# Decode-sample attention in pairs: two samples in the two column halves of the TensorE array, pages as 2 KB rows

## The chip, the cores and the metric

The kernel runs on one core of one Trainium2 chip. The metric is the device time of one execution in microseconds (us). The core has five engines that work side by side: TensorE (PE, with its weight loads listed as PEld), VectorE (DVE), ScalarE (ACT), GpSimd (POOL) and SyncE (SP), which here only reads page numbers and issues DMAs.

## The reference, cut to what matters

One inference step of a two-layer decoder for a prompt of 256 tokens and 8 decode samples of 4 tokens each. Layer 0 is a recurrent (RG-LRU) mixer, layer 1 is latent attention; each is followed by a PEER expert mixer over 16384 experts. What the change touches is the attention of layer 1 for the samples: every sample has 1024 cached positions in 8 pages, which a page table names.

```python
def mla_attend(q_lat, q_rope, segments, w_uv):
    scores = []
    for c, kr, mask in segments:
        s = (jnp.einsum('bqhc,bkc->bhqk', q_lat, c, preferred_element_type=jnp.float32)
             + jnp.einsum('bqhr,bkr->bhqk', q_rope, kr, preferred_element_type=jnp.float32)) * SOFTMAX_SCALE
        if mask is not None:
            s = jnp.where(mask, s, NEG_INF)
        scores.append(s)
    p = jax.nn.softmax(jnp.concatenate(scores, axis=-1), axis=-1)
    ...
        o_lat.append(jnp.einsum('bhqk,bkc->bqhc', p[..., off:off + tk].astype(c.dtype), c))
    ...
    return jnp.einsum('bqhc,chv->bqhv', sum(o_lat), w_uv)
```

For a sample, `c` is the cached latent (1024 x 256) and the 32 new positions of all samples under a mask, `kr` the rotary key (width 32). There are 16 heads, so 16 heads x 4 tokens make 64 queries in each sample.

## The kernel before, in words

Everything is float32. The tokens (256 prompt and 32 sample tokens, 288 in all) lie along the free dimension. Weights come as a stream of 592 tiles of 512 KB into four slots `raw` (L287). Most of the time goes to the two expert mixers (`experts`, one after each layer). Between them lies the attention of layer 1: projections, 32 prompt items (two blocks of 128 queries by 16 heads: `p_scores`, `p_turn`, `p_values`), then the 8 samples, then `v_up` (L644) and the output projection `w_o`.

For a sample `b` the engines do this. PE, in `s_scores(b)`: the 64 queries of the sample are the weights (64 columns of the array, output partitions 0 to 63), the cached keys stream through: two halves of 512 positions, each three matmuls (two 128-row chunks of the latent, then the rotary part on 32 rows: L601), and a small one over the 32 new positions (L604). PE transposes the probabilities into `ps[6]` and `ps[7]` (`s_turn(b)`, L617, L618), ACT copies them to `PTS` (L955, L956), PE multiplies them with the cached latent (`s_values(b)`, L626, L627), ACT copies the result to `OS` (L962), PE transposes it at the next turn (L612), ACT copies it to `OL` (L952). PE's own order is `s_scores(b+1)`, `s_turn(b)`, `s_values(b)`.

SP loads the pages. For each sample it reads 8 page numbers into registers (`page_numbers`, L303: a load, a register operation and an assertion each), and issues 8 DMAs of 192 KB for the transposed keys (`pkeys`, rows of 1.5 KB: 256 words of latent and 128 words of rotary key padded with zeros from 32 to 128 partitions) and 8 DMAs of 128 KB for the latent as it lies in the cache (`plat`, rows of 1 KB), both in `load_pages` (L299). There are two buffers of each. The keys of sample b+2 wait for the scores of sample b, its latent for the values of sample b: two separate waits. PE's waits in `s_scores` and `s_values` are separate too (`keys_in`, `lat_in`). After the pages SP goes on with the `w_o` tiles (L287).

The first pages are loaded during the prompt attention. POOL gathers the sample queries into `QLS` and `QRP` (L1329, L1331) and then waits for the second expert mixer.

Of the kernel before, what the change touches and what calls it, by code (L numbers as in the profile page):

```python
# [27 lines left out]
ALU = mybir.AluOpType  # L28
ACT = mybir.ActivationFunctionType
AX_X = mybir.AxisListType.X  # L30

P = 128
# [6 lines left out]
NPAGES = PAST // PAGE  # L39
NPOOL = 80  # L40
# [59 lines left out]
def build(nc, a, o):  # L100
    with ExitStack() as ctx:
# [105 lines left out]
        smask = at("smask", 25024, [HEADS * DS, DB, NSAMP])  # L207
        CR = at("CR", 30000, [P, LC, TOK])
        QLS = at("QLS", 25600, [P, LC, DB, HEADS * DS])
        QRP = at("QRP", 26624, [ROPE, DB, HEADS * DS])  # L210
# [4 lines left out]
        PTS = at("PTS", 29952, [P, NPAGES + 1, HEADS * DS])  # L215
        PS = [at(f"PS{b}", HL + 1024 + 1088 * b, [HEADS * DS, PAST + NSAMP]) for b in range(2)]
        OS = at("OS", HL, [HEADS * DS, LAT])

        PKW = LAT + PAGE  # L220
        plat = [at(f"plat{b}", 30976 + b * NPAGES * LAT, [P, NPAGES, LAT]) for b in range(2)]
        pkeys = [at(f"pkeys{b}", 30976 + NPAGES * (2 * LAT + b * PKW), [P, NPAGES, PKW]) for b in range(2)]
# [13 lines left out]
        keys_in = [sem("keys_in0"), sem("keys_in1")]  # L236
        lat_in = [sem("lat_in0"), sem("lat_in1")]
        os_ready = sem("os_ready")
# [18 lines left out]
        gate_ready = sem("gate_ready")  # L257
# [23 lines left out]
        def _(sp):  # L281
# [8 lines left out]
            for phase, count in PHASES:  # L290
                t0 = FIRST[phase]
                if phase == "w_o":
# [3 lines left out]

                    def load_pages(numbers, dst, cols, loaded):
                        for j, pg in enumerate(numbers):
                            sp.dma_start(dst[:, j, :], a["pool"][bass.ds(pg, 1), :, cols].rearrange("a p f -> (a p) f"))\  # L299
                                .then_inc(loaded, 16)  # L300
# [34 lines left out]
        def _(pe):  # L335
# [252 lines left out]
            def s_scores(b):  # L588
                bk = 3 * (b % 2)
                pe.wait_ge(keys_in[b % 2], 16 * NPAGES * (b // 2 + 1))  # L590
                if b >= 2:
                    pe.wait_ge(p_exp, 32 + b - 1)
                else:
                    pe.wait_ge(ol_ready, 33)
                q = [QLS[:, c, b, :] for c in range(LC)] + [QRP[:, b, :]]
                for half in range(2):
                    pg = slice(4 * half, 4 * half + 4)
                    keys = [pkeys[b % 2][:, pg, c * PAGE:(c + 1) * PAGE] for c in range(LC)]
                    keys.append(pkeys[b % 2][0:ROPE, pg, LAT:])
                    for k in range(3):  # L600
                        pe.matmul(ps[bk + half][0:64, :], q[k], keys[k], start=k == 0, stop=k == 2)  # L601
                keys = [CT[:, c, SEQ:TOK] for c in range(LC)] + [KR[:, SEQ:TOK]]
                for k in range(3):
                    mm = pe.matmul(ps[bk + 2][0:64, 0:NSAMP], q[k], keys[k], start=k == 0, stop=k == 2)  # L604
                mm.then_inc(sc_done, 1)

            def s_turn(b):

                if b >= 1:
                    pe.wait_ge(os_ready, b)  # L610
                    for c in range(LC):
                        mm = pe.transpose(ps[7][:, LAT + 64 * c:LAT + 64 * c + 64], OS[:, c * P:(c + 1) * P],  # L612
                                          ident[0:64, 0:64])
                if b < DB:
                    pe.wait_ge(p_ready, 32 + b + 1)
                    for j in range(NPAGES):
                        pe.transpose(ps[6][:, 64 * j:64 * j + 64], PS[b % 2][:, j * P:(j + 1) * P], ident[0:64, 0:64])  # L617
                    mm = pe.transpose(ps[7][0:NSAMP, 448:512], PS[b % 2][:, PAST:PAST + NSAMP], ident[0:64, 0:64])  # L618
                mm.then_inc(pt_done, 1)

            def s_values(b):
                pe.wait_ge(lat_in[b % 2], 16 * NPAGES * (b // 2 + 1))
                pe.wait_ge(pt_ready, 32 + b + 1)
                out = ps[7][0:64, 0:LAT]
                for j in range(NPAGES):
                    pe.matmul(out, PTS[:, j, :], plat[b % 2][:, j, :], start=j == 0, stop=False)  # L626
                pe.matmul(out, PTS[0:NSAMP, NPAGES, :], CN[0:NSAMP, 2, :], start=False, stop=True).then_inc(pv_done, 1)  # L627

            s_scores(0)
            for b in range(DB + 1):  # L630
                if b + 1 < DB:
                    s_scores(b + 1)
                s_turn(b)
                if b < DB:
                    s_values(b)

            pe.wait_ge(ol_ready, 32 + 2)
# [16 lines left out]
        def _(act):  # L654
# [226 lines left out]
            act.wait_ge(cnt_done, 1)  # L881
            for nb, (n0, rows) in enumerate(BLOCKS):
# [55 lines left out]
            def s_exp(b):  # L938
                bk = 3 * (b % 2)
                act.wait_ge(nm_ready, 32 + b + 1)  # L940
                st = stat[0:64, b % 2, :]
                for k in range(2):
                    act.activation(PS[b % 2][:, 512 * k:512 * k + 512], ps[bk + k][0:64, :], ACT.Exp,  # L943
                                   bias=st[:, 1:2], scale=SCALE, accum_out=st[:, 2 + k:3 + k])
                act.activation(PS[b % 2][:, PAST:], PS[b % 2][:, PAST:], ACT.Exp, bias=st[:, 1:2], scale=SCALE,  # L945
                               accum_out=st[:, 4:5]).then_inc(p_exp, 1)

            def s_turn(b):
                act.wait_ge(pt_done, 32 + b + 1)
                if b >= 1:  # L950
                    n0 = SEQ + DS * (b - 1)
                    ins = act.activation(OL[:, :, :, n0:n0 + DS], ps[7][:, LAT:LAT + P].rearrange(  # L952
                        "p (c h t) -> p c h t", c=LC, t=DS), ACT.Copy)
                if b < DB:
                    act.activation(PTS[:, 0:NPAGES, :], ps[6][:].rearrange("p (j q) -> p j q", q=64), ACT.Copy)  # L955
                    act.activation(PTS[0:NSAMP, NPAGES, :], ps[7][0:NSAMP, 448:512], ACT.Copy).then_inc(pt_ready, 1)  # L956
                else:
                    ins.then_inc(ol_ready, 1)

            def s_out(b):  # L960
                act.wait_ge(pv_done, 32 + b + 1)
                act.activation(OS[:], ps[7][0:64, 0:LAT], ACT.Copy).then_inc(os_ready, 1)  # L962

            s_exp(0)
            for b in range(DB + 1):
                s_turn(b)
                if b + 1 < DB:
                    s_exp(b + 1)
                if b < DB:
                    s_out(b)  # L970
# [515 lines left out]
```

## Time and profile before

| what | value |
|---|---|
| median of 3 runs | 2691.4 us (2690.96 to 2692.49) |
| span of the profiled execution | 2687.5 us |
| PE busy | 2446.1 us, 91% |
| DVE, ACT, POOL busy | 50%, 44%, 38% |
| DMA | 341.73 MB, mean 127 GB/s |
| 8 samples (1417.4 to 1529.9 us) | 112.5 us, PE busy 103.1 us |
| `v_up` (1529.9 to 1538.4 us) | 8.5 us |

Times within the execution are us from the start of its span. PEclk is the granted clock of TensorE as a share of 2.4 GHz; 0.5 is its lower level of 1.2 GHz. The span is the time between the first and the last instruction; 3.9 us lie between it and the median of the runs.

### The profile page before, as it was taken

The page shows a single profiled execution, that of the slowest core. Times are in us where ns is not written, and L with a number is a line of the kernel's source. Part 1 is how long each engine was busy: PE and PEld are TensorE (multiplying, and loading weights), DVE is VectorE, ACT ScalarE, POOL GpSimd, SP SyncE. Part 2 cuts the span into 40 slices and gives each one's busy share as a digit, 9 for nine tenths or more (in the row PEclk, how much of TensorE's full clock was granted, in tenths as well). Part 3 has the DMA queues.
Part 4 walks back from the last instruction along what each step waited for, and adds up shares of the span by engine and source line. Part 5 has one row for each costly group of instructions (what it writes and reads, how often), then busy time and mean ns, then how long its engine had stood idle before and what let it go on. Part 6 is the DMA issues. An engine that isn't in the chain of part 4 may idle for free.

```text
span 2687.5 us, 49513 instructions
## 1 busy us (share of the span) xinstructions
PE 2446.1 (91%) x16250; PEld 2273.9 (85%) x16250; DVE 1337.0 (50%) x3215; ACT 1189.5 (44%) x2395; POOL 1013.1 (38%) x788
## 2 busy tenths in 40 slices
PE   7989999997668999998899989999999667999998
PEld 5789999997568999996674479999998557999997
DVE  4219960006995555554152125990001997555555
ACT  3344444544544444442252235444454544444444
POOL 0068888786550000000000036998877553000000
PEclk9999999998668999998999899999999777999999
DMA  3343444441003444443224444444443001444443
GB/s 135 128 142 137 156 154 164 159 164 63 0 0 124 165 164 164 164 164 132 69 79 141 133 141 134 148 156 159 164 162 133 0 0 49 167 165 166 164 164 111
DMA packets 107473, 341.73 MB, mean 127 GB/s; under 512 B 12466, under 2 KB 30610, under 8 KB 106514
## 3 DMA queue, kind: packets, MB, share of 16 engines
q1 hardware_dynamic: 103968, 333.76, 36.8%
q10 hardware_dynamic: 3442, 7.19, 0.8%
q8 instruction: 32, 0.52, 0.1%
q14 instruction: 31, 0.25, 0.0%
HBM read 338.65 MB, written 1.66 MB: 127 GB/s over the span
## 4 chain that ended last, share of the span: by engine, by line
PE 29%; issue 14%; DVE 4%; POOL 4%; DVEq 1%; ACT 0%; POOLq 0%; DMA 0%; ACTq 0%
PE ps L476 15%; POOL lo L1338 4%; PE ps L397 4%; PE ps L399 4%; PE ps L398 4%; DVE ohj L1095 3%; PE ps L530 1%; DVE HB L1103 1%; PE ps L371 1%; DVEq L1095 0%; PE ps L346 0%; PE ps L458 0%; DVE RT L991 0%; DVE X L995 0%; DMA QR<-QRC 0%
## 5 line engine op out<-in xcount | busy, mean ns | idle before, releaser
L1338 POOL TENSOR_TENSOR lo<-raw,hi 128x512 fp32r<-128x512 f32 x576 | 798.5, 1394 | 529.0 <-ACT hi L693 528.6
L693 ACT ACTIVATE hi<-raw 128x512 fp32r<-128x512 f32 x1088 | 655.1, 625 | 483.3 <-PE ps L399 483.3
L397 PE MATMUL ps<-XH,hi 128*128 128x288 f32 x2304 | 687.2, 298 | 35.8 <-POOL lo L1338 18.8
L398 PE MATMUL ps<-XL,hi 128*128 128x288 f32 x2304 | 681.6, 296 | 0.0
L399 PE MATMUL ps<-XH,lo 128*128 128x288 f32 x2304 | 679.4, 295 | 0.0
L476 PE MATMUL ps<-WH,hi 128*128 128x288 f32 x2048 | 605.3, 296 | 9.7 <-DVE lo L1133 9.7
L476 PE MATMUL ps<-WH,lo 128*128 128x288 f32 x2048 | 605.9, 296 | 0.0
L476 PE MATMUL ps<-WL,hi 128*128 128x288 f32 x2048 | 605.4, 296 | 0.0
L397 PEld LDWEIGHTS ps<-XH,hi 128*128 128x128 f32 x2304 | 433.5, 188 | 42.2 <-POOL lo L1338 24.5
L399 PEld LDWEIGHTS ps<-XH,lo 128*128 128x128 f32 x2304 | 435.7, 189 | 0.0
L398 PEld LDWEIGHTS ps<-XL,hi 128*128 128x128 f32 x2304 | 434.5, 189 | 0.1
L476 PEld LDWEIGHTS ps<-WH,hi 128*128 128x128 f32 x2048 | 386.5, 189 | 10.3 <-DVE lo L1133 10.3
L476 PEld LDWEIGHTS ps<-WL,hi 128*128 128x128 f32 x2048 | 386.4, 189 | 0.0
L476 PEld LDWEIGHTS ps<-WH,lo 128*128 128x128 f32 x2048 | 386.4, 189 | 0.0
L458 PE MATMUL ps<-ohj,ohi 128*128 128x128 f32 x1152 | 242.4, 386 | 128.0 <-DVE ohj L1095 115.3
L458 PEld LDWEIGHTS ps<-ohj,ohi 128*128 128x128 f32 x1152 | 217.5, 286 | 152.8 <-issue 149.6
L1095 DVE TENSOR_SCALAR ohj<-iota,JT,GT 128x128 f32<-128x128 f32 x576 | 262.2, 520 | 149.5 <-ACT HB L720 149.5
L1133 DVE TENSOR_TENSOR lo<-raw,hi 128x512 fp32r<-128x512 f32 x512 | 329.4, 684 | 0.0
L1132 DVE TENSOR_TENSOR WL<-HB,WH 128x288 fp32r<-128x288 f32 x256 | 117.5, 459 | 398.2 <-ACT hi L693 398.2
L802 ACT ACTIVATE WH<-HB 128x288 fp32r x256 | 113.7, 444 | 438.5 <-PE ps L476 434.5
L1347 POOL TENSOR_TENSOR ohi<-iota,IT 128x512 f32<-128x512 f32 x144 | 151.9, 1057 | 157.6 <-PE ps L458 147.4
L1329 POOL COPY QLS<-QL 128x512 f32<-128x512 f32 x2 | 1.2, 614 | 527.8 <-ACT QL L903 527.8
(219 smaller groups left out, 2070.3 us busy)
## 6 DMA issues: line engine op xcount, KB each, us to landing
raw<-in_stream SPq DMA_DIRECT2D x592, 512.0 KB, 3.3
pkeys<-in_pool SPq DMA_DIRECT2D x64, 192.0 KB, 3.2
plat<-in_pool SPq DMA_DIRECT2D x64, 128.0 KB, 2.3
SK<-in_sk ACTq DMA_DIRECT2D x2, 1024.0 KB, 6.2
X<-in_x SPq DMA_DIRECT2D x1, 1152.0 KB, 5.4
out_y<-X SPq DMA_DIRECT2D x1, 1152.0 KB, 4.2
wg<-in_wg ACTq DMA_DIRECT2D x1, 1024.0 KB, 10.3
wuk<-in_wuk ACTq DMA_DIRECT2D x1, 1024.0 KB
```

The source lines that it names most:

```text
L397: pe.matmul(ps[s][:, 0:TOK], h, XH[:, c, :], start=c == 0, stop=False)
L398: pe.matmul(ps[s][:, 0:TOK], h, XL[:, c, :], start=False, stop=False)
L399: mm = pe.matmul(ps[s][:, 0:TOK], r, XH[:, c, :], start=False, stop=c == DC - 1)
L458: mm = pe.matmul(ps[u][:, t * P:(t + 1) * P], ohi[u][:, t, :], ohj[u][:, t, :], start=True, stop=True)
L476: mm = pe.matmul(ps[c][:, 0:TOK], x[k % 4][:, w], y[s % 2][:], start=first and n == 0, stop=last and n == 2, skip_group_check=True)
L693: act.activation(hi[k % 4][:], raw[s][:, half * HALF:(half + 1) * HALF], ACT.Copy)\
L802: act.activation(WH[s % 2][:], at_chunk(HB, i * SLOTS + s), ACT.Copy)
L1095: ins = dve.tensor_scalar(ohj[u][:, t, :], iota[:], JT[:, bass.ds(n, 1)], GT[:, bass.ds(n, 1)], ALU.is_equal, ALU.mult)
L1132: dve.tensor_tensor(WL[s % 2][:], hbr, WH[s % 2][:].bitcast(F32), ALU.subtract)
L1133: dve.tensor_tensor(lo[k % 4][:], raw[s][:, half * HALF:(half + 1) * HALF], hi[k % 4][:].bitcast(F32), ALU.subtract).then_inc(lo_ready, 1)
L1338: pool.tensor_tensor(lo[k % 4][:], raw[k // 2][:, half], hi[k % 4][:].bitcast(F32), ALU.subtract)\
L1347: pool.tensor_tensor(ohi[u][:], iota[:].unsqueeze(1).broadcast_to([P, 4, P]), IT[:, bass.ds(i * 16 + 4 * u, 4)].unsqueeze(2).broadcast_to( ...
```

## The change

Samples are taken in four pairs (`PAIRS`). The even sample of a pair uses columns 0 to 63 of the array and writes partitions 0 to 63, the odd one columns 64 to 127 and partitions 64 to 127; their matmuls alternate in program order. The softmax works on 128 partitions. The probabilities of a pair are transposed as 128 x 128 blocks into two banks. The rotary parts stand on 128 rows, with zeros that POOL writes (`pkr`, `KRZ`, `QRP`, the tail of `PTS`). A page's latent comes once as rows of 2 KB (cached and transposed side by side), and its rotary key as a second DMA of 32 rows of 512 B. There are two sets of pair buffers. The second set lies over `QL` and `QR`, which the prompt attention still reads. Core of the diff, SP first:

```diff
+                    sp.wait_ge(pkr_zero, 1)
...
                     coming = page_numbers(0)
                     for b in range(DB):
                         numbers = coming
-                        if b >= 2:
-                            sp.wait_ge(sc_done, 32 + b - 1)
-                        load_pages(numbers, pkeys[b % 2], slice(LAT, LAT + PKW), keys_in[b % 2])
+                        q, half = b // 2 % 2, b % 2
+                        if b == 2:
+                            sp.wait_ge(sc_done, 32)
+                            sp.wait_ge(qs_ready, 1)
+                            sp.wait_ge(pkr_zero, 2)
+                        if b >= 4 and half == 0:
+                            sp.wait_ge(pv_done, 32 + b // 2 - 1)
+                        for j, pg in enumerate(numbers):
+                            sp.dma_start(page[q][half][:, j, :], a["pool"][bass.ds(pg, 1)].rearrange("a p f -> (a p) f"))\
+                                .then_inc(page_in[q], 16)
+                            sp.dma_start(pkr[q][half][0:ROPE, j, :], a["kpool"][bass.ds(pg, 1)].rearrange("a p f -> (a p) f"))\
+                                .then_inc(page_in[q], 16)
                         if b + 1 < DB:
                             coming = page_numbers(b + 1)
-                        if b >= 2:
-                            sp.wait_ge(pv_done, 32 + b - 1)
-                        load_pages(numbers, plat[b % 2], slice(0, LAT), lat_in[b % 2])
```

PE:

```diff
+            def s_scores(p):
+                bk = 3 * (p % 2)
+                pe.wait_ge(page_in[p % 2], 16 * 4 * NPAGES * (p // 2 + 1))
+                if p >= 2:
+                    pe.wait_ge(pt_ready, 32 + p - 1)
...
+                    for k in range(3):
+                        for b in range(2):
...
+                            pe.matmul(ps[bk + half][64 * b:64 * b + 64, :], q[b][k], keys, start=k == 0, stop=k == 2)
...
+            def s_turn_out(p):
+                pe.wait_ge(os_ready, p + 1)
...
+            def s_turn(p):
+                pe.wait_ge(p_ready, 32 + p + 1)
+                if p:
+                    pe.wait_ge(ol_ready, 33 + p)
+                for j in range(NPAGES):
+                    pe.transpose(ps[6 + j // 4][:, (j % 4) * P:(j % 4 + 1) * P], PS[p % 2][:, j * P:(j + 1) * P], ident[:])
...
+            def s_values(p):
+                pe.wait_ge(pt_ready, 32 + p + 1)
+                for j in range(NPAGES + 1):
+                    for b in range(2):
...
             s_scores(0)
+            for p in range(PAIRS + 1):
+                if p + 1 < PAIRS:
+                    s_scores(p + 1)
+                if p:
+                    s_turn_out(p - 1)
+                if p < PAIRS:
+                    s_turn(p)
+                    s_values(p)
```

POOL:

```diff
+                    pool.wait_ge(x_ready, DC)
+                    pool.memset(CN[:, 2, :], 0.0)
+                    for b in range(2):
+                        ins = pool.memset(pkr[0][b][:], 0.0)
+                    ins.then_inc(pkr_zero, 1)
+                    pool.wait_ge(kr_ready, 1)
+                    pool.memset(KRZ[:], 0.0).then_inc(krz, 1)
...
+                    pool.wait_ge(p_ready, 32)
+                    pool.wait_ge(pt_done, 32)
+                    pool.memset(PTS[:, NPAGES, :], 0.0).then_inc(pts_zero, 1)
+                    pool.wait_ge(sc_done, 32)
+                    pool.wait_ge(qs_ready, 1)
+                    for b in range(2):
+                        ins = pool.memset(pkr[1][b][:], 0.0)
+                    ins.then_inc(pkr_zero, 1)
```

ACT and DVE do for a pair what they did for a sample, on 128 partitions; ACT copies `PTS` in two pieces of 128 x 512 and the output in `s_turn_out` in two of 128 x 128.

## Rows read from the trace of the kernel before

**Rows 1.** The page: span, and busy time of the engines (part 1).
```profile
span 2687.5 us, 49513 instructions
PE 2446.1 (91%) x16250; PEld 2273.9 (85%) x16250; DVE 1337.0 (50%) x3215; ACT 1189.5 (44%) x2395; POOL 1013.1 (38%) x788
```

**Rows 2.** Busy time by stretch: the eight samples; the header names the columns.
```profile
core 0: us, PE busy (x) PEld busy (x) DVE busy (x) ACT busy (x) POOL busy (x), PEclk, DMA share, GB/s
1417.40:1529.90 112.50, 103.09 (x376) 44.06 (x376) 23.47 (x73) 23.92 (x80) 0.00 (x0) 0.88 0.51 159
```

**Rows 3.** Waits of PE from 1417.4 to 1530 us: total, times, longest.
```profile
PE ps L626 <- ACT PTS L956: 8.1, 8, 1.0
```

**Rows 4.** Timeline of PE, one sample: start, duration, engine, line, operation, count, idle before.
```profile
1449.84 1.93 PE L601 MATMUL ps<-pkeys,QLS 128*64 128x512 f32 x4
...
1455.56 0.42 PE L604 MATMUL ps<-CT,QLS 128*64 128x32 f32 x4
...
1456.13 0.33 PE L612 MATMUL ps<-ident,OS 64*128 64x64 f32 x2
...
1456.30 0.67 PE L617 MATMUL ps<-ident,PS 64*128 64x64 f32 x8
...
1458.06 5.28 PE L626 MATMUL ps<-plat,PTS 128*64 128x256 f32 x16 [1.03 <-ACT PTS L956]
...
1463.84 1.93 PE L601 MATMUL ps<-pkeys,QLS 128*64 128x512 f32 x4
```

**Rows 5.** Timeline of SP's DMA issues: start, duration of the group, count.
```profile
1350.83 4.03 SPq L299 DMA_DIRECT2D pkeys<-in_pool  x8
1359.44 5.12 SPq L299 DMA_DIRECT2D plat<-in_pool  x8
1364.77 4.01 SPq L299 DMA_DIRECT2D pkeys<-in_pool  x8
...
1450.07 3.82 SPq L299 DMA_DIRECT2D plat<-in_pool  x8
```

**Rows 6.** Line L299 alone: durations ns min/median/max, first and last start; landing.
```profile
L299 SPq DMA_DIRECT2D pkeys<-in_pool x64: 332/333/371, 1350.8 to 1500.0; - x64
L299 SPq DMA_DIRECT2D plat<-in_pool x64: 328/333/1184, 1359.4 to 1508.8; - x64
...
DMA to landing us min/median/max: 1.9/2.7/5.6
```

**Rows 7.** Timeline of the last prompt item, and POOL's nearest operation (busy us, mean ns).
```profile
1414.73 0.38 PE L563 MATMUL ps<-ident,PP 128*128 128x128 f32 x2
...
L1329 POOL COPY QLS<-QL 128x512 f32<-128x512 f32 x2 | 1.2, 614 | 527.8 <-ACT QL L903 527.8
```

**Rows 8.** Timelines: two column halves in use (v_up), and the whole array.
```profile
1529.94 7.52 PEld L644 LDWEIGHTS ps<-OL,wuv 128*64 128x64 f32 x64 [0.51 <-ACT OL L952]
1529.95 8.03 PE L644 MATMUL ps<-OL,wuv 128*64 128x288 f32 x64 [0.37 <-ACT OL L952]
...
1267.71 16.95 PE L371 MATMUL ps<-XN,raw 128*128 128x288 f32 x64
```

**Rows 9.** Timeline: the values of the first sample, and of the last.
```profile
1431.65 3.64 PE L626 MATMUL ps<-plat,PTS 128*64 128x256 f32 x16 [0.87 <-ACT PTS L956]
...
1528.14 0.64 PE L627 MATMUL ps<-CN,PTS 32*64 32x256 f32 x2
```

**Rows 10.** Busy time by stretch (columns as in Rows 2): PE idle, and PE after it.
```profile
1260.10:1265.60 5.50, 0.04 (x1) 0.00 (x0) 4.91 (x13) 0.53 (x2) 0.00 (x0) 0.80 0.28 97
1265.70:1270.20 4.50, 4.50 (x10) 3.21 (x11) 1.74 (x2) 0.59 (x2) 0.00 (x0) 0.50 0.00 0
```

**Rows 11.** Busy time by stretch: DMA share and GB/s with SP issuing `w_o` tiles back to back.
```profile
1509.00:1512.00 3.00, 3.00 (x20) 1.29 (x19) 0.45 (x2) 0.00 (x0) 0.00 (x0) 1.00 0.89 273
```

**Rows 12.** Timeline of ACT at one turn of a sample.
```profile
1457.06 0.28 ACT L952 ACTIVATE OL<-ps 128x128 f32<-128x128 f32 x1 [6.74 <-PE ps L618]
1457.24 0.59 ACT L955 ACTIVATE PTS<-ps 128x512 f32<-128x512 f32 x1
```

More of the change, by code:

```diff
@@ L39 @@
 NPAGES = PAST // PAGE
+PAIRS = DB // 2
 NPOOL = 80
@@ L596, in s_scores @@
                 for half in range(2):
                     pg = slice(4 * half, 4 * half + 4)
-                    keys = [pkeys[b % 2][:, pg, c * PAGE:(c + 1) * PAGE] for c in range(LC)]
-                    keys.append(pkeys[b % 2][0:ROPE, pg, LAT:])
                     for k in range(3):
-                        pe.matmul(ps[bk + half][0:64, :], q[k], keys[k], start=k == 0, stop=k == 2)
-                keys = [CT[:, c, SEQ:TOK] for c in range(LC)] + [KR[:, SEQ:TOK]]
+                        for b in range(2):
+                            keys = page[p % 2][b][:, pg, LAT + k * PAGE:LAT + (k + 1) * PAGE] if k < LC else \
+                                pkr[p % 2][b][:, pg, :]
+                            pe.matmul(ps[bk + half][64 * b:64 * b + 64, :], q[b][k], keys, start=k == 0, stop=k == 2)
@@ L603, in s_scores @@
+                keys = [CT[:, c, SEQ:TOK] for c in range(LC)] + [KRZ[:]]
                 for k in range(3):
-                    mm = pe.matmul(ps[bk + 2][0:64, 0:NSAMP], q[k], keys[k], start=k == 0, stop=k == 2)
+                    for b in range(2):
+                        mm = pe.matmul(ps[bk + 2][64 * b:64 * b + 64, 0:NSAMP], q[b][k], keys[k], start=k == 0, stop=k == 2)
                 mm.then_inc(sc_done, 1)
[L607 to L618, printed above, removed]
-                mm.then_inc(pt_done, 1)
@@ L621, in s_values @@
[L621 to L627, printed above, removed]
-            s_scores(0)
[L630 to L635, printed above, removed]
@@ new lines, in s_values @@
+            def s_values(p):
+                pe.wait_ge(pt_ready, 32 + p + 1)
+                for j in range(NPAGES + 1):
+                    for b in range(2):
+                        val = page[p % 2][b][:, j, 0:LAT] if j < NPAGES else CN[:, 2, :]
+                        mm = pe.matmul(ps[6][64 * b:64 * b + 64, 0:LAT], PTS[:, j, 64 * b:64 * b + 64], val,
+                                       start=j == 0, stop=j == NPAGES)
+                mm.then_inc(pv_done, 1)
+            s_scores(0)
@@ L960, in s_out, with s_turn @@
[L960 to L970, printed above, removed]
+            def s_turn(p):
+                act.wait_ge(pt_done, 32 + p + 1)
+                if p == 0:
+                    act.wait_ge(pts_zero, 1)
+                for h in range(2):
+                    act.activation(PTS[:, 4 * h:4 * h + 4, :], ps[6 + h][:].rearrange("p (j q) -> p j q", q=P), ACT.Copy)
+                act.activation(PTS[0:NSAMP, NPAGES, :], ps[3 * (p % 2) + 2][0:NSAMP, P:2 * P], ACT.Copy).then_inc(pt_ready, 1)
@@ L971, in _ @@
+            s_exp(0)
+            for p in range(PAIRS + 1):
+                if p < PAIRS:
+                    if p:
+                        s_turn_out(p - 1)
+                    s_turn(p)
+                    if p + 1 < PAIRS:
+                        s_exp(p + 1)
+                    s_out(p)
+                else:
+                    s_turn_out(p - 1)
             for k in range(HEADS // 2):
@@ L1324, in _ @@
                 if l == 1:
+                    pool.wait_ge(x_ready, DC)
+                    pool.memset(CN[:, 2, :], 0.0)
+                    for b in range(2):
+                        ins = pool.memset(pkr[0][b][:], 0.0)
+                    ins.then_inc(pkr_zero, 1)
+                    pool.wait_ge(kr_ready, 1)
+                    pool.memset(KRZ[:], 0.0).then_inc(krz, 1)
+                    pool.wait_ge(krz, 1)
+                    pool.tensor_copy(KRZ[0:ROPE, :], KR[:, SEQ:TOK])
                     pool.wait_ge(proj_evac, EVAC["q_lat"] + 32)
+                    link(pool.memset(QRP[:], 0.0))
                     pool.wait_ge(qr_in, 16 * 4)
```

114 lines of the change are left out of this document (58 added, 56 removed).

## The prediction

> **What bounds the kernel now.** I read the page first: TensorE is busy 2446.1 of 2687.5 us [rows 1]; almost all of that is the two expert mixers, which the change leaves alone. Then the stretches: the eight samples take 112.5 us, from 1417.4 to 1529.9, with PE busy for 103.1 of them, DVE and ACT for some 24 each, and the DMA share at 0.51 [rows 2]. So PE sets this stage. The waits say the same: all PE waits for in it is the copy of the transposed probabilities, 8 times about 1.0 us [rows 3]; the other waits of PE in the stage are under 1 us each and none is for a page. The timeline shows the pattern: from one start of scores to the next 14.0 us (1449.84 to 1463.84); scores 6.3 us up to the transposes at 1456.13, turn and wait 1.9 us, values from 1458.06 to the next scores 5.8 us [rows 4]. Seven such rounds, and a last one, are the stage.
>
> Then the queue that could come next. SP issues 8 page DMAs in 4.0 us [rows 5], 333 ns of it in each DMA instruction whether that moves 192 or 128 KB [rows 6]; the rest is register work. (4.01 - 0.33) / 7 = 0.525 us from one to the next (the group at 1364.77). Between the start of the first keys and of the first latent lie 8.61 us (1350.83 to 1359.44); less 8 x 0.525 this leaves 4.4 us, which is the reading of the next 8 page numbers. For one sample SP therefore needs 4.2 + 4.4 + 4.2 = 12.8 us of a 14.0 us round. It isn't late today only because it is spread over the round: the keys for sample b+2 go out once scores b are done, during values; its latent once values b are done, during scores (latent at 1450.07, 0.2 us into the next scores) [rows 5].
>
> **The change, step by step.** (1) *Column halves.* The trace shows what two halves give: in `v_up`, which writes partitions 0 to 63 and 64 to 127 in turn, 64 matmul instructions of 288 columns take 8.03 us, 0.125 us each by the total and 0.122 if the tail of the last one (some 0.2 us) is taken off, against 16.95 / 64 = 0.265 with the whole array [rows 8]. So two halves run side by side. Scaled by columns an instruction costs 0.122 x 512 / 288 = 0.216 us in the scores and 0.108 in the values. Scores of a pair: 2 halves x 3 chunks x 2 samples x 2 instructions = 24 x 0.216 = 5.2 us, and 12 small ones 0.8 us (6 take 0.57 from 1455.56 to 1456.13 [rows 4]; between 0.6 and 1.1 for 12). S = 6.0 us, against 2 x 6.3. Values: 9 x 2 x 2 = 36 x 0.108 = 3.9 us, against 2 x (3.64 + 0.5) = 8.3 at full clock [rows 9]. The rope on 128 rows is within these numbers: it costs no column and removes two changes of shape in each sample.
>
> The Trainium skill (TensorE: Matmul & The Clock Gate, "Part 3: Packing small matmuls") speaks against this: a weight load is to overlap a running matmul only when its row group differs, and two column halves have the same one. By that rule every load of 0.13 us would stand in the open and a pair would cost some 8 us more. The trace disagrees: in `v_up` PEld is busy for 7.52 of the same 8.03 us [rows 8].
>
> (2) *Turn.* Nine transposes of 128 x 128: between 0.7 us (as the 64-wide ones, 8 in 0.67 [rows 4]) and 2.0 (9 x 0.22, from 2 in 0.38 to 0.44 [rows 7]); I take 1.1. ACT then copies two pieces of 0.59 and one of 0.20 instead of 0.28 + 0.59 [rows 12] and the small one: PE's wait of 1.03 becomes 1.4. New is `s_turn_out`: two transposes, and the turn behind them waits for two copies of 0.28: 1.0 us.
>
> (3) *Softmax on 128 partitions.* The same number of instructions for twice the samples; it is hidden, before and after.
>
> (4) *The loads.* This is where the time goes. Both samples of a pair, keys and latent, now hang on one semaphore and one wait. Queued on SP for a pair: 16 DMAs (8 pages, 8 rope), 8 page numbers, 16 DMAs. The rope DMA moves only 16 KB, but the instruction takes 333 ns for either size seen, so it is priced like the others; bounds are nothing and 0.525. Issue: 16 x 0.525 + 4.4 + 15 x 0.525 = 20.7 us to the last start, and 2.7 us from an issue to its landing (1.9 to 5.6) [rows 6], with 0.3 for the release: L = 23.7 us. The data do not set it: a group of 16 carries 2.23 MB in 8.4 us, 265 GB/s, just under what the trace reaches while SP issues back to back (273 GB/s at a share of 0.89 [rows 11]).
>
> When may a load start? Set 1 (pair 1) lies over QL and QR: it waits for the last prompt scores, and for POOL's zeroing, which itself waits for the last prompt transposes, 1415.1 [rows 7]. POOL then clears 128 x 128 and twice 128 x 1024. The trace has no memset of that size: between nothing and 1.2 us for each 128 x 1024 (a copy of 128 x 512 takes 0.61 [rows 7]); the copy is nearest, so I take 1.9 us in all. SP is released at 1417.2. Pair 2 waits for the values of pair 0, pair 3 for those of pair 1.
>
> And who waits for the load? PE's order is scores(p+1), turn(p), values(p). So PE stands at scores(p+1) with turn(p) and values(p) queued behind it, though their data are there. And the buffers of pair p+2 come free only with values(p), after scores(p+1). PE has then nothing to do but scores(p+2): each of the last three loads is exposed whole but for the first, which covers scores(0). The round is L + scores + turn + values, no overlap.
>
> (5) *Clock.* After an idle time of 5.5 us PE ran 4.5 us at 0.50, its level of 1.2 GHz [rows 10]. After 17 to 24 us without work each scores starts so: between 0 and 3.4 us more; I take 2.0. The stage of today has a mean clock of 0.88 [rows 2]: 0.24 of it, 27 us, at the lower level, 3.4 us a sample, and half of that, 1.7 us, lost. I take 1.0 for each values, between 0 and 1.7.
>
> (6) *Rest of the moved work.* Zeroing set 0, `CN` and `KRZ` on POOL lies beside projections, POOL being idle there; QRP's memset adds 0.6 us before `qs_ready`, needed only at 1417. Cover gone, each would cost under 3 us. The `w_o` tiles are issued some 21 us after values(1), long before they are read. Nothing.
>
> **Sum.** Scores(0) begins at 1417.4 as now and is hidden. Pair 1 is in at 1417.2 + 23.7 = 1440.9. Round 0: 8.0 (scores 1 with its slow start) + 1.1 + 1.4 + 3.9 + 1.0 = 15.4, values(0) end at 1456.3. Load 23.7, 1480.0; round 1 with `s_turn_out` 16.4, 1496.4. Load, 1520.1; round 2, 1536.5. Last turn and values: 1.0 + 1.1 + 1.4 + 3.9 + 0.8 = 8.2, 1544.7. From the last values to `v_up` 1.2 us now (1528.7 [rows 9] to 1529.95 [rows 8]), 1.6 with two copies: 1546.3. Against 1529.95 that is 16.3 us later. Everything behind shifts by it: 2687.5 + 16.3 = 2703.8 in the profiled execution, and 2691.4 + 16.3 = 2707.7 as median (3.9 us above the span, kept).
> In other terms: PE's part of the stage falls from 112.5 to some 64 us, and 65 us of standing before pages come (17.5 + 2 x 23.7), 129 in all.
>
> **Rivals.** *A, the forecast*: 2707.7. Its own range comes from the clock (seven charges of 10 us together, 0 to 17), landing (-2 to +9 over three loads) and the turn (-1 to +3): not all at once, 2700 to 2718.
> *B, the halves do not run side by side* for these shapes (two streams of 512 columns from different buffers): scores cost 24 x 0.43 = 10.3, values 8.0. Three scores and four values pay: 3 x 5.1 + 4 x 4.1 = +31.7, 2739. `v_up` speaks against it [rows 8].
> *C, SP's queue is stopped by the data.* One group of 8 took 5.12 instead of 4.01 us, with one DMA instruction of 1.18 us [rows 5, 6]. If each group of 8 pays 1.1 us: 4 x 1.1 x 3 = +13, 2721. The rate asked for is at the edge [rows 11], so this is real.
> *D, the load is shorter than issue makes it; this one ends on the other side.* The place is SP's issue of the 48 exposed rope DMAs. If they cost nothing, L falls by 8.4 us, three times: -25, 2682.5. If the data then bind (4.46 MB at 273 GB/s is 16.3, with 2.7 landing 19.0 us), -14, 2693.6. It decides against the old kernel below L = 23.7 - 16.3 / 3 = 18.3 us, by more than 0.2% below 16.5. Against it: 333 ns for every size seen [rows 6].
> The Trainium skill (DMA: Bandwidth & Descriptors, "Issuing engines are not separate DMA queues") holds that the time to initiate a DMA is usually small beside the DMA, which is D. Here the trace has 0.525 us of issue against 0.7 us of data for 192 KB at 273 GB/s, and less for 128 KB, so issue isn't small.
>
> **How the numbers follow.** A 0.76, B 0.06, C 0.08, D 0.10, of which half ends faster by over 0.2% and half within it. What a measurement here can tell from no change is about 0.2%, 5.4 us. Faster 0.05, same 0.05, slower 0.90. The range takes A's own and C: 2698 to 2722; B and D, 0.16, stay outside, and a little of A.
>
> **What would show it.** Right: PE idle three times before the line of the scores for 17 to 24 us, released by a page DMA; SP issuing 32 DMAs and 8 number reads in about 21 us behind each `pv_done`; the whole stage, scores(0) to `v_up`, near 129 us instead of 112.5; score instructions starting in pairs, a pair's scores near 6 us at full clock; DMA share below 0.5 in the stage. Wrong if PE's idle times there are under 18 us from values(p) to scores(p+2) (D: look at the length of a rope DMA's issue), if a pair's scores last over 10 us at full clock (B), or if SP's groups stretch (C).

## The result and the profile after

The changed kernel takes 2705.6 us as the median of 4 runs (2703.0 to 2712.8), against 2691.2 for the kernel before (4 runs, 2690.8 to 2692.5): 14.4 us more, a ratio of 1.006 with a 95% interval of 1.0046 to 1.0075. It is slower. The forecast was 2707.7.

| | before | after |
|---|---|---|
| span of the profiled execution | 2687.5 us | 2711.0 us |
| scores(0) to `v_up` | 1417.4 to 1529.9, 112.5 us | 1420.3 to 1553.1, 132.8 us |
| PE busy in it | 103.1 us | 57.3 us |
| DMA share in it | 0.51 | 0.37 |
| `v_up` to the end | 1157.6 us | 1157.9 us |

The profiled execution of the changed kernel was the slowest of its four. Of its 23.5 us, 20.3 lie in this stage, 0.3 behind it, and 2.9 ahead of it, 1.5 of them already within the first 22 us, long before the samples. In the runs below scores(0) began anywhere between 1413.5 and 1420.2 us, so these 2.9 us can't be put down to the change. On another chip the same kernel had 129.7 us in the stage (below). The stage by the busy-time view (stretch, PE, PEld, DVE, ACT and POOL busy, granted clock, DMA share, GB/s), to be held beside [rows 2], with two of the stretches in which PE stood:

```profile
1420.30:1553.10 132.80, 57.28 (x332) 27.25 (x332) 12.04 (x37) 14.84 (x48) 0.00 (x0) 0.70 0.37 117
1426.00:1445.10 19.10, 0.00 (x1) 0.00 (x0) 2.97 (x9) 1.75 (x6) 0.00 (x0) 0.61 0.59 189
1460.10:1483.70 23.60, 0.00 (x0) 0.00 (x0) 0.00 (x0) 0.38 (x1) 0.00 (x0) 0.59 0.61 189
1445.10:1448.50 3.40, 3.36 (x8) 1.00 (x10) 0.00 (x0) 0.00 (x0) 0.00 (x0) 0.50 0.00 0
```

PE's work was nearly halved, and in the second and third stretch no engine computes anything for the most part: all wait for pages. The last line is the start of scores(1), at a granted clock of 0.50. PE's waits in the stage (engine, line, whom it waited for, total, times, longest), the answer to [rows 3]:

```profile
PE ps L607 <- DMA pkr<-in_kpool: 66.9, 3, 24.1
PE ps L634 <- ACT PTS L966: 5.3, 4, 1.3
PE ps L625 <- ACT OL L977: 1.9, 3, 0.6
PE ps L617 <- ACT OS L970: 1.0, 2, 0.5
```

Of the 75.5 us in which PE is idle in the stage, three waits make up 66.9; before there was none for a DMA. The timeline of PE over rounds 0 and 1 shows where they stand, and what [rows 4] has become:

```profile
1425.68 0.32 PE L611 MATMUL ps<-KRZ,QRP 128*64 128x32 f32 x4
1445.14 3.68 PE L607 MATMUL ps<-page,QLS 128*64 128x512 f32 x8 [19.14 <-DMA pkr<-in_kpool]
...
1453.46 1.09 PE L625 MATMUL ps<-ident,PS 128*128 128x128 f32 x8
1454.39 0.27 PE L626 MATMUL ps<-ident,PS 128*32 128x128 f32 x1
1455.98 3.67 PE L634 MATMUL ps<-page,PTS 128*64 128x256 f32 x32 [1.31 <-ACT PTS L966]
1459.49 0.60 PE L634 MATMUL ps<-CN,PTS 128*64 128x256 f32 x4
1483.75 3.68 PE L607 MATMUL ps<-page,QLS 128*64 128x512 f32 x8 [23.66 <-DMA pkr<-in_kpool]
...
1495.10 5.29 PE L634 MATMUL ps<-page,PTS 128*64 128x256 f32 x32 [1.31 <-ACT PTS L966]
1500.22 0.60 PE L634 MATMUL ps<-CN,PTS 128*64 128x256 f32 x4
1524.89 3.68 PE L607 MATMUL ps<-page,QLS 128*64 128x512 f32 x8 [24.07 <-DMA pkr<-in_kpool]
```

Each round is load, scores, turn, values, with nothing beside the load. SP's timeline for the load of pair 2, released when values(0) end at about 1460.1:

```profile
1460.27 0.33 SPq L316 DMA_DIRECT2D page<-in_pool  x1
1460.79 0.33 SPq L318 DMA_DIRECT2D pkr<-in_kpool  x1
...
1468.35 0.33 SPq L318 DMA_DIRECT2D pkr<-in_kpool  x1
1473.29 0.33 SPq L316 DMA_DIRECT2D page<-in_pool  x1
...
1481.00 0.33 SPq L318 DMA_DIRECT2D pkr<-in_kpool  x1
```

16 issues in 8.1 us, 4.9 us from the last of them to the next page DMA, in which the page numbers of the odd sample are read, 16 more in 7.7 us, and the last lands 2.7 us after its issue. A rope DMA of 16 KB costs the same 0.33 us of instruction as one of 256 KB ([rows 6] had it for 128 and 192 KB).

### The profile page after: what moved, and what is told of

It is laid out like the page before. It is cut to its first block, busy times and chain, and to the rows that moved or that the text cites. A ratio compares the mean times of both kernels' runs of the same rounds, so it can differ in the third digit from the quotient of the medians.

```text
span 2711.0 us, 49358 instructions
## 1 busy us (share of the span) xinstructions
PE 2407.3 (89%) x16206; PEld 2261.6 (83%) x16206; DVE 1326.2 (49%) x3179; ACT 1180.7 (44%) x2363; POOL 1015.5 (37%) x797
## 4 chain that ended last, share of the span: by engine, by line
PE 32%; issue 12%; DVE 5%; POOL 4%; DVEq 1%; ACT 0%; POOLq 0%; ACTq 0%
PE ps L481 15%; POOL lo L1379 4%; PE ps L402 4%; PE ps L404 4%; PE ps L403 4%; DVE ohj L1116 3%; PE ps L535 1%; DVE HB L1124 1%; PE ps L559 1%; PE ps L578 1%; PE ps L376 1%; PE ps L560 1%; DVEq L1116 0%; PE ps L545 0%; PE ps L568 0%
## 5 line engine op out<-in xcount | busy, mean ns | idle before, releaser
L463 PE MATMUL ps<-ohj,ohi 128*128 128x128 f32 x1152 | 247.9, 393 | 123.6 <-DVE ohj L1116 111.8
L772 ACT ACTIVATE ohi<-ohi 128x512 f32<-128x512 f32 x144 | 90.7, 630 | 164.6 <-POOL ohi L1388 164.0
```

The source lines that it names most:

```text
L463: mm = pe.matmul(ps[u][:, t * P:(t + 1) * P], ohi[u][:, t, :], ohj[u][:, t, :], start=True, stop=True)
```

## The experiments

All differences are of medians, with the runs of the kernel before on the same chip.

**The changed kernel again.**

> The changed kernel itself, beside the variants on one chip, to have its difference from the kernel before with a narrow interval. Theory A: +14 us (ratio 1.005 to 1.006). Its executions lay 10 us apart (2703 to 2713), those of the kernel before 2 to 6; where the clock's slow slices fall on scores and values differs between executions.

2705.4 against 2686.8 us: +18.6, ratio 1.0067 (1.0054 to 1.0081), a little more than on the first chip. Its stage was 129.7 us (1418.6 to 1548.3). The following runs are held against both: +14.4 and +18.6.

**PE's order alone.**

```diff
             for p in range(PAIRS + 1):
-                if p + 1 < PAIRS:
-                    s_scores(p + 1)
                 if p:
                     s_turn_out(p - 1)
                 if p < PAIRS:
                     s_turn(p)
                     s_values(p)
+                if p + 1 < PAIRS:
+                    s_scores(p + 1)
```

ACT's order is changed to match.

> Changed kernel with PE's order turn(p), values(p), scores(p+1) instead of scores(p+1), turn(p), values(p) (ACT's order follows: output copy before the exponential). The loads, their count and their buffers stay as they are. Theory A (the loads are exposed because PE's order puts scores(p+1) ahead of values(p), so that the buffers come free only after the scores that wait): values(0) now end at about 1437, before pair 1 has landed, and SP runs without pause, 25.6 us a pair (21.2 of issue and 4.4 of number reads). scores(1) at 1445, scores(2) near 1470, scores(3) near 1495, v_up near 1517: stage 96 instead of 133 us, total about 2669. Rival 1 (the loads' own length sets the stage, whatever PE's order): waits before scores stay 19 to 24 us, total 2706. Rival 2 (the softmax, about 5 us a pair, now in the open, eats the gain): stage about 115, total near 2688.

2678.7 us against 2686.2: -7.5, ratio 0.9968 (0.9956 to 0.9979); I had expected 2669. Same loads, same buffers, and 22 to 26 us less than the changed kernel. PE's waits:

```profile
PE ps L625 <- DVE PS L1324: 19.1, 4, 5.1
PE ps L607 <- DMA pkr<-in_kpool: 10.4, 3, 4.4
```

The waits for pages fall from 66.9 to 10.4 us: the order is the cause. The gain was smaller than I expected, 101.5 us of stage where I had 96: behind the 4.7 to 5.1 us in which PE stands for the softmax, the clock is lower, and the 32 matmuls of the values over the cached pages take 5.8 to 6.5 us instead of 3.7. The order alone was exchanged here; the one semaphore for all of a pair's loads stayed, and what two separate ones would give was not run.

```profile
1429.33 1.97 PE L625 MATMUL ps<-ident,PS 128*128 128x128 f32 x8 [5.05 <-DVE PS L1324]
...
1432.82 6.53 PE L634 MATMUL ps<-page,PTS 128*64 128x256 f32 x32 [1.31 <-ACT PTS L966]
```

SP has no wait left between pair 1 and the `w_o` tiles, so the pair's 26.8, 26.2 us (from 1443.08 to 1469.90 to 1496.12) are SP's.

**Page numbers read ahead of the wait.**

```diff
-                    coming = page_numbers(0)
+                    coming = {0: page_numbers(0), 1: page_numbers(1)}
...
-                        if b + 1 < DB:
-                            coming = page_numbers(b + 1)
+                        if half == 1 and b + 2 < DB:
+                            coming = {b + 1: page_numbers(b + 1), b + 2: page_numbers(b + 2)}
```

> Changed kernel; SP reads the page numbers of both samples of the coming pair before it waits for the buffers, instead of those of the odd sample between the two groups of DMAs. Same number of reads and of DMAs. Theory A (a load lasts as long as SP issues it, number reads included): each of the three exposed loads loses 4.4 us, waits of PE before scores from 19.1, 23.7, 24.1 to about 14.7, 19.3, 19.7 us, total -13, about 2692. Rival C (data bind: 4.46 MB at the 273 GB/s seen is 16.3 us plus 2.7 of landing, 19.0): nearly the same, since 19.0 lies below 19.3, but then single DMA issues stretch beyond 0.33 us and the waits stay above 20 us: -8 or less. Rival (number reads are hidden already): 2706.

2692.7 against 2686.2 us: +6.5, so 8 to 12 us below the changed kernel. The wait view says it more sharply:

```profile
PE ps L607 <- DMA pkr<-in_kpool: 53.2, 3, 19.7
```

66.9 has become 53.2, -13.7 for a forecast of -13.2; single waits 14.4, 19.2, 19.7. The number reads were in the path.

**No rope DMAs.** The rotary part over the cached pages is left out.

```diff
-                            sp.dma_start(pkr[q][half][0:ROPE, j, :], a["kpool"][bass.ds(pg, 1)].rearrange("a p f -> (a p) f"))\
-                                .then_inc(page_in[q], 16)
```

> Changed kernel without the 64 DMAs of the cached rotary keys: the rotary part of the scores over the cached pages is left out (it is computed with zeros), everything else stays. SP issues 8 DMAs a sample instead of 16, 4.19 MB a pair instead of 4.46. Theory A (issue binds, 0.52 us for a 16 KB DMA too): each load loses 16 x 0.52 = 8.4 us, if the data can be had that fast; total -25, about 2680. If the data bind then (4.19 MB at 273 GB/s = 15.4, plus 2.7): load 18.1 us, -17, about 2689, and DMA issues stretch. Rival D (the small DMAs cost nearly nothing): 2706 or a few us less.

2686.5 against 2686.2 us, ratio 1.0004 (0.9994 to 1.0014): 14 to 18 us below the changed kernel, near the smaller of the two gains expected (17 us, the data bind). PE's wait, by the wait view:

```profile
PE ps L605 <- DMA page<-in_pool: 48.0, 3, 18.0
```

SP's timeline of the issues for pair 2, and the view of its DMAs from issue to landing:

```profile
1449.24 12.48 SPq L316 DMA_DIRECT2D page<-in_pool  x16
...
DMA to landing us min/median/max: 2.4/3.9/5.3
```

Issue for a pair now takes 12.5 us instead of 21, but the pages were in only at 1466.4, 17.2 us after the first issue: landing grows from 2.7 (the changed kernel) to 3.9 us in the median. So issue is what binds in the changed kernel, and the data bind some 6 us below it: each wait fell by 6.0 to 6.6 us, not by 8.4.

**One DMA a page, rows of 2.5 KB.** `pkr`, its zeroing and `kpool` go; the page's row has the padded rotary key, as before.

```diff
-        PGW = 2 * LAT
+        PGW = 2 * LAT + PAGE
...
-                            keys = page[p % 2][b][:, pg, LAT + k * PAGE:LAT + (k + 1) * PAGE] if k < LC else \
-                                pkr[p % 2][b][:, pg, :]
+                            keys = page[p % 2][b][:, pg, LAT + k * PAGE:LAT + (k + 1) * PAGE]
```

> Changed kernel with one DMA of 320 KB for each page (rows of 2.5 KB, the rotary key in them padded with zeros to 128 rows, as the kernel before has it) instead of one of 256 KB and one of 16 KB. SP issues 8 DMAs a sample instead of 16; 5.24 MB a pair instead of 4.46; POOL has no keys to zero, so the first exposed load starts near 1414.5 instead of 1420.2. Issue alone: 4.2 + 4.4 + 3.7 + 2.7 = 15.0 us a load. Data at the 273 GB/s seen: 19.2 + 2.7 = 21.9 us. The run without rope DMAs (waits 17.4 and 18.0) says that the data bind once issue is halved. So: waits before scores about 10, 22, 22 instead of 19.1, 23.7, 24.1, total 13 us below the changed kernel. If only issue counted: waits 4, 15, 15, total 33 us below it.

2686.1 against 2686.8 us: -0.6, ratio 0.9996 (0.9987 to 1.0006), 15 to 19 below the changed kernel. Waits 8.1, 19.2 and 19.7 us where I had 10, 22 and 22: the rows of 2.5 KB moved at 290 to 296 GB/s, faster than the 273 of [rows 11]. It moves more bytes than the changed kernel and is quicker: the two small costs of the 2 KB rows, a second DMA for each page and POOL's zeroing ahead of the first load, are both loss. The first wait shows the second of them: the load of pair 1 now starts 5.7 us ahead of scores(0) (1412.26 against 1417.94), in the changed kernel with it (1420.29 against 1420.31). The memsets of `pkr` take only 1.8 us of that. In POOL's program they stand behind the memset of `PTS`, which waits for the last prompt transposes, while they themselves need no more than the last prompt scores. What their exchange alone would give was not run.

**Rope on 128 rows alone, on the kernel before.**

```diff
-                    keys.append(pkeys[b % 2][0:ROPE, pg, LAT:])
+                    keys.append(pkeys[b % 2][:, pg, LAT:])
```

and zeroed `QRP` and `KRZ` as in the change.

> The kernel before with one part of the change alone: the rotary matmuls of the samples on 128 rows (keys with the zeros that are there already, queries and new keys zeroed by POOL) instead of 32. Theory: at each change of shape the weight load waits for the running matmul, 0.81 instead of 0.29 us before the load; scores of a sample fall from 6.3 to about 5.7 us, eight samples -4 to -5 us, total -0.15 to -0.2%. Rival: 128 rows cost more than 32 (more rows to read), no gain or a loss.

2678.7 against 2686.8 us: -8.1, ratio 0.997 (0.9958 to 0.9982), twice what I expected. The timeline, beside [rows 4]:

```profile
1430.35 1.93 PE L602 MATMUL ps<-pkeys,QLS 128*64 128x512 f32 x4
...
1437.90 3.64 PE L627 MATMUL ps<-plat,PTS 128*64 128x256 f32 x16 [1.03 <-ACT PTS L957]
1441.47 0.64 PE L628 MATMUL ps<-CN,PTS 32*64 32x256 f32 x2
```

A sample's scores take 5.6 us instead of 6.3 (1430.35 to 1435.97), and its round 11.7 instead of 14.0 (1430.35 to 1442.08). Of the 2.3 us, 0.7 are the shape; the other 1.6 are values at full clock, 3.64 us instead of 5.28. All eight values take 3.64 us here. The stage lasts 102.3 us instead of 112.5 in this execution, which was the fastest of its six, and its mean clock is 0.97 where it was 0.88 [rows 2], by the busy-time view (columns as above):

```profile
1413.50:1515.80 102.30, 89.02 (x376) 41.37 (x376) 23.48 (x73) 23.90 (x80) 0.00 (x0) 0.97 0.56 175
```

And a line of the wait view:

```profile
PE ps L602 <- DMA pkeys<-in_pool: 3.7, 2, 2.3
```

It is what is late next: with a round of 11.7 us SP's 12.8 for a sample bind, and PE waits for keys twice. That the clock also stays up once the scores change shape no more is what the run shows; why, it does not.

**PE kept busy while the pages come.**

```diff
+                for n in range((0, 18, 24, 24)[p]):
+                    pe.matmul(ps[bk + n % 2][:], CT[:, 0, 0:P], wuv[:, 0, 0:512], start=True, stop=True)
                 pe.wait_ge(page_in[p % 2], 16 * 4 * NPAGES * (p // 2 + 1))
```

> Changed kernel with 18, 24 and 24 extra matmuls of 512 columns (on data at hand, into the banks that the scores overwrite) ahead of the page waits of scores 1, 2 and 3; PE is busy instead of idle while the pages come. Theory A (the scores after a wait start at 1.2 GHz): scores(1) to scores(3) fall from 8.3, 7.8, 7.7 us to about 5.7, values by up to 1 us each where the lower level had followed; total -6 to -9, about 2698. Rival (the longer scores come from reading freshly landed data or from the DMAs beside them, not from the clock): 2706, scores still near 8 us at full clock.

2705.2 against 2686.2 us: +19.0. No gain, and it does not decide between the two theories: the filling ended early, PE still stood, and two of the three scores ran slowly (the first line is the filling).

```profile
1421.91 15.72 PE L600 MATMUL ps<-wuv,CT 128*128 128x512 f32 x36
1442.12 3.68 PE L609 MATMUL ps<-page,QLS 128*64 128x512 f32 x8 [4.49 <-DMA pkr<-in_kpool]
...
1519.56 1.94 PE L609 MATMUL ps<-page,QLS 128*64 128x512 f32 x8 [3.35 <-DMA pkr<-in_kpool]
```

So it was made longer, 23, 27 and 27 matmuls:

> Changed kernel with 23, 27 and 27 filling matmuls instead of 18, 24 and 24. In the first such run PE still stood 4.5, 3.1 and 3.4 us before the pages came, and two of the three scores stages ran at the lower clock all the same (7.8, 7.3, 5.6 us). Theory A: with under 1 us of standing all three take 5.6 to 5.8 us; stage from scores(0) to v_up near 127 us instead of 130 to 133, total 3 to 6 us below the changed kernel. Rival: the data set their length, 7 to 8 us remain.

2702.5 against 2689.1 us: +13.4, ratio 1.0052 (1.0035 to 1.0068). PE stood at most 1.3 us, and all three scores took 5.6 us, as this line of the timeline:

```profile
1477.17 1.94 PE L609 MATMUL ps<-page,QLS 128*64 128x512 f32 x8 [0.61 <-DMA pkr<-in_kpool]
```

The stage was 126.0 us (1415.4 to 1541.4) against 129.7. That is the forecast mechanism and about its size in the trace; in the medians, +13.4 against +14.4 and +18.6, the gain is too small to be told with confidence. The long scores were the clock, not the data: the pages had just landed here too, and the granted clock of these scores was 1.00, against 0.72 and 0.77 for the two slow ones of the run before. The values were not cured. Those of pairs 1 and 3 still took 5.36 us over the cached pages instead of 3.67, though PE had stood at most 1.3 us before them, so standing is not all that puts them at the lower clock. What else does stays open.

**One half of the array after the other.**

```diff
-                    for k in range(3):
-                        for b in range(2):
+                    for b in range(2):
+                        for k in range(3):
...
-                for j in range(NPAGES + 1):
-                    for b in range(2):
+                for b in range(2):
+                    for j in range(NPAGES + 1):
```

> Changed kernel with the matmuls of a pair in the order all of the even sample, then all of the odd one (within each half of the scores, the small scores and the values), instead of alternating. If the array picks matmuls of the other column half ahead of those queued, as far as it sees, v_up's groups of four instructions run side by side and so would the scores' groups of six: 2.6 us for half the scores as now. The values have groups of 18 instructions for each half: if it does not look that far ahead, they fall to one at a time: 36 x 0.21 = 7.7 us instead of 3.7 to 4.1. If order does not matter at all: everything as now. If only strict alternation works, scores take 10.3 us.

One run, 2716.2 us. Values(0) in this run, and in the changed kernel above:

```profile
1451.82 3.73 PE L634 MATMUL ps<-page,PTS 128*64 128x256 f32 x18 [1.31 <-ACT PTS L966]
...
1455.60 2.97 PE L634 MATMUL ps<-page,PTS 128*64 128x256 f32 x13
1458.40 0.59 PE L634 MATMUL ps<-CN,PTS 128*64 128x256 f32 x2
```

7.2 us instead of 4.1: nearly one matmul at a time, 3.7 us for 18 instructions. The scores, in groups of six instructions, took 6.5 instead of 5.7 us (1415.5 to 1422.0, full clock): in part side by side. So the halves do run side by side in the change, and for the values that hangs on the order: in groups of 18 the overlap is nearly gone, in groups of six (the scores) part of it is. `v_up`, with groups of four and full overlap, had hidden that [rows 8].

**Order, one DMA a page, and then also a filled softmax wait.** The first two edits together:

> Both: PE's order turn, values, scores(p+1), and one DMA of 2.5 KB rows for each page. With the order alone SP was busy without a pause and set 26.4 us a pair. Now SP needs 17.2 us a pair, the data 19.2, PE's own chain scores 6 to 8, softmax 4.9, turn 3, values 4 to 6: about 20. Stage near 82 to 86 us instead of 101.5 (order alone) and 112.5 (kernel before); total 27 to 30 us below the kernel before. If instead the rate of the DMAs falls with the longer rows or the buffers' release binds, a pair stays near 25 us and the gain near 10 us.

2662.1 against 2686.8 us: -24.7, ratio 0.9906 (0.9891 to 0.9921), a little less than the 27 to 30 expected, with the stage at 84.7 us. PE waits once for pages, 0.4 us; rounds of 21.3, 20.4 us are PE's own, with values of 5.9 to 6.5 us at the lower clock:

```profile
1450.54 1.97 PE L619 MATMUL ps<-ident,PS 128*128 128x128 f32 x8 [4.70 <-DVE PS L1318]
...
1454.04 6.27 PE L628 MATMUL ps<-page,PTS 128*64 128x256 f32 x32 [1.31 <-ACT PTS L960]
```

Hence the last edit, in `s_turn`:

```diff
+                for n in range(5):
+                    pe.matmul(ps[3 * ((p + 1) % 2)][:], CT[:, 0, 0:P], wuv[:, 0, 0:512], start=True, stop=True)
                 pe.wait_ge(p_ready, 32 + p + 1)
```

> The run with PE's order changed and one DMA a page, plus five matmuls of 512 columns on data at hand (their result is overwritten) while PE waits for the softmax. Theory A (the values ran at 1.2 GHz because PE stood 4.7 us before them): the four values stages fall from 5.9 to 6.5 us to near 3.7, the transposes from 1.97 to 1.1; a pair from 20.2-21.3 to about 18; then the pages may come late by a few us (19.2 us a pair at 273 GB/s, 17.7 at the 296 seen with 2.5 KB rows). Total 5 to 9 us below that run, 30 to 33 below the kernel before. Rival (the lower clock has another cause, the filling changes nothing): values stay near 6 us, total the same or a little more.

2649.7 against 2689.1 us: -39.4, ratio 0.9856 (0.984 to 0.9873). This version beats both kernels. PE's timeline:

```profile
1428.92 5.32 PE L630 MATMUL ps<-page,PTS 128*64 128x256 f32 x32 [1.31 <-ACT PTS L962]
...
1434.51 1.88 PE L601 MATMUL ps<-page,QLS 128*64 128x512 f32 x8
...
1440.35 4.46 PE L616 MATMUL ps<-wuv,CT 128*128 128x512 f32 x10
1445.22 1.09 PE L621 MATMUL ps<-ident,PS 128*128 128x128 f32 x8 [0.41 <-DVE PS L1320]
...
1447.73 3.67 PE L630 MATMUL ps<-page,PTS 128*64 128x256 f32 x32 [1.31 <-ACT PTS L962]
...
1454.85 2.39 PE L601 MATMUL ps<-page,QLS 128*64 128x512 f32 x8 [3.00 <-DMA page<-in_pool]
```

The stage by the busy-time view:

```profile
1415.60:1492.50 76.90, 65.81 (x372) 31.89 (x372) 12.06 (x37) 14.86 (x48) 0.00 (x0) 0.96 0.61 216
```

The group of ten at L616 is the filling; the transposes behind it take 1.1 us instead of 2.0, and the values of three pairs 3.7 instead of 6. Those of pair 0 (the first line) took 5.3 with the same filling ahead of them. The stage is 76.9 us, at a mean clock of 0.96 and 216 GB/s, against 84.7 us at 0.76 without the filling: 7.8 us. That is within the 5 to 9 expected; the medians lie 14.7 us apart (-24.7 and -39.4), but they come from two chips, and of the 13.4 us between the two profiled executions 5.6 lie outside the stage, where the kernels are the same. So the filling is shown to give 7.8 us, not 14.7. A pair takes 17 to 20 us, and pair 2 comes 3.0 us late: the data are next.

## Why the prediction was right, point by point

**The loads in the path** (step 4 of the change): right in mechanism and size. Forecast from the end of values to the next scores 23.7 us; measured 23.66 and 24.07, and 19.14 for the first where I had 17.5. There the release was as forecast, 2.2 us after the prompt's last transposes let POOL go (1418.08 to 1420.29, memsets of 0.20 and twice 0.92 us; forecast 2.1). Of the 1.6 us more, 1.1 are a longer load, in which one page DMA's issue took 1.6 us; the other 0.5 are a shorter scores(0), and its start 0.2 us nearer to the release than assumed. PE's order as the cause is shown by its exchange alone (page waits 66.9 to 10.4 us), issue and number reads as the length by the two runs that take them out. Rival D's place was right, its price not: rope DMAs cost as much as others, and without them the data bind at 17.4 to 18.0 us of wait, near the 19.0 reckoned there. Rival C came in single DMAs, one of 1.6 us among the 64 page DMAs of the profiled execution and one of 1.3 in the other, not in every group. The Trainium skill's sentence in "DMA: Bandwidth & Descriptors" ("Issuing engines are not separate DMA queues"), that the time to initiate a DMA is usually small beside the DMA itself, does not hold for this load: its 32 issues and 8 number reads took 21.1 us, while its 4.46 MB would take 16.6 us (an estimate) at the 269 GB/s of the run without rope DMAs (1458 to 1464 us). It is the rope DMAs that do this: 0.52 us of issue for 16 KB, 0.06 us of data at that rate, against 0.97 us of data for a page of 256 KB.

**The halves** (step 1): S = 6.0 and values 3.9 at full clock; measured 5.7 and 4.1. The kernel before with rope on 128 rows took 5.6 us for one sample's scores, the change 5.7 for two, which puts rival B out. The second figure that the prediction set against the weight-load rule was misread: 7.52 us is the time from the first weight load of `v_up` to the last, and the busy-time view has PEld busy for 5.53 us in it.

```profile
1529.90:1538.40 8.50, 8.03 (x64) 5.53 (x64) 0.00 (x0) 3.26 (x8) 0.00 (x0) 1.00 0.01 2
```

The conclusion holds all the same, since PE is busy for 8.03 us beside them. The "some 8 us" that loads in the open would cost left out the 12 small ones of the scores: 72 loads of 0.13 us are 9.4. The rule on weight loads of the Trainium skill ("TensorE: Matmul & The Clock Gate", Part 3), that a weight load runs beside matmuls only in another row group, did not bind: with both halves in use 36 loads and matmuls fit in 4.1 us. What I had not seen is that the result hangs on the order of the matmuls. I had taken `v_up` as proof for any order.

**The turn** (2): transposes 1.1 to 1.2, the wait for `PTS` 1.31 (forecast 1.4), `s_turn_out` with its wait 1.07 (1.0), but 1.55 in the last turn, where PE also waits 0.49 us for the copy of the output. **The clock** (5): scores after a wait 8.3, 7.8, 7.7 us, which is 2.0 to 2.6 above 5.7 (forecast 2.0); values 4.1 to 5.8, mean 5.3 (4.9). The filling shows that it is the clock, for the scores; the values were at the lower clock even where PE had not stood long, and no run tells why.

**The sum.** 128.9 us for the stage; 132.8 in the profiled execution, 129.7 in the other. Of the 3.9 us, 1.3 lie ahead of scores(1), 0.4 in the third wait, 1.9 in the four values (21.3 us together, forecast 19.4) and 0.5 in the last turn; the scores gave 0.2 back. The profiled execution's 2711.0 has 2.9 us more from ahead of the stage, which no term held; the median, 2705.6, lies 2.1 below the forecast. That closeness is in part luck: the executions lie between 2703.0 and 2712.8, and the same kernel was 14.4 us slower than the kernel before on one chip and 18.6 on the other, with 16.3 forecast.

**Terms that were wrong without consequence.** The rope on 128 rows, said to cost no column and to remove two changes of shape in each sample, removes four (PE's weight loads stand 0.81 us instead of 0.29 at four places of a sample), and alone it is worth 8.1 us; in a round 1.6 of 2.3 us come through the clock. I priced the kernel before's lower clock (27 us of the stage at half) as given, and did not ask what in the stage brought it about. The rate of [rows 11], 273 GB/s, was taken for what the trace reaches; the last latent DMAs, with rows of 1 KB, were issued only just before it, and in the 3 us behind it the same trace moved 315 GB/s at a share of 0.90. Last, the keys of the kernel before do not go out during the values, as the prediction read [rows 5]; from the second group on they follow the latent at once, in the scores.

```profile
1454.10 4.04 SPq L299 DMA_DIRECT2D pkeys<-in_pool  x8
```

That is 0.2 us behind the latent issued from 1450.07, with scores running to 1456.13. After the first group of keys SP waits only for values, 12.5 us in six waits, so its 12.8 us of work a sample had little room in a round of 14.0.

## What to carry to other kernels

Before two work items are fused to halve an engine's time, write down for each buffer which instruction frees it and where that stands in the engine's order against the instruction that waits for the next fill: separate buffers and waits for keys and latent had let a 12.8 us load hide in a 14 us round, one joint wait behind scores(p+1) hid nothing but scores(0). The order of PE is the part of this that a run shows. Price a load by its issue too: here DMAs times 0.52 us plus page numbers times 0.55 us, and only then by bytes. When the wait is gone, look at the clock behind the next short wait.

## What the runs showed of the hardware that I had not expected

- How far two column halves overlap hangs on the order of their matmuls: 4.1 us alternating against 7.2 for 36 instructions of 256 columns in two groups of 18 (at a granted clock of 1.00 both times), 5.7 against 6.5 us for scores in groups of six. Groups of four in `v_up` overlap fully [rows 8].
- After PE had stood 4.7 to 5.1 us the transposes and values ran at the lower clock (values 5.9 to 6.5 instead of 3.7 us); five matmuls without use in that wait brought three of the four values back to 3.7 us and the stage from 84.7 to 76.9.
- Without changes of shape (32 rows to 128) between the matmuls of the scores the stage's mean clock was 0.97 instead of 0.88. Which of the two does this, the longer stand of the weight loads (0.81 instead of 0.29 us) or the rows in use, stays open: no run separates them.
- After a wait of 3.35 us scores ran at full clock once (5.6 us), after 3.12 and 4.49 us they did not (7.3, 7.8): the same kernel, the same execution. In the kernel before with rope on 128 rows waits of only 2.29 and 1.46 us for keys were followed by slow scores (7.3 instead of 5.6 us).
- DMAs with rows of 2.5 KB moved 290 to 296 GB/s at a share of 0.85 to 0.87, against 269 at 0.86 with rows of 2 KB (the run without rope DMAs, 1458 to 1464 us).
